# The down product of four feed-forward stages as seven block products in place of eight, with the weight sums and hidden sums on GpSimd

## The chip, the cores and the metric

The kernel runs on one core of a Trainium2 chip. The metric is the device time of one execution in microseconds (us), the median of several runs. Everything is 32-bit floating point: 256 tokens (S) of width 1024 (D).

## The reference, cut to what matters

The program is two transformer layers (each a feed-forward stage, a mixing stage, a second feed-forward stage), then a second kind of mixing stage, then a mixture of 32 experts. The change lies in the four feed-forward stages. Each computes, with 2816 hidden features (F):

```python
h = rmsnorm(x, norm)
hidden = silu(h @ w_gate) * (h @ w_up)     # 256 x 2816
x = x + 0.5 * (hidden @ w_down)            # 2816 x 1024, the down product
```

## The kernel before, in words

**Splits.** Every weight that TensorE multiplies is first split into a high and a low part: ScalarE (ACT) copies a piece of 128x1024 from `raw` to a rounded `whi` (L830), VectorE (DVE) subtracts, `wlo = raw - whi` (L1285). The pieces go through a ring of six slots (`SLOTS`). SyncE fills `raw` by DMA, a batch of three (gate, up, down) per pair of hidden chunks; two batches fit.

**A chunk** is 128 hidden features; a feed-forward stage has 22 of them, in 11 pairs. For each chunk TensorE computes gate and up (eight matmuls of 512 columns, L2125, and eight of 256, L2131, for each of the two), into one of two pairs of PSUM banks (`G_`, `U_`), and the down product of the chunk before (`chunk`, `down`: four outputs `Y`, each three matmuls of 512 columns, L2084 to L2086: high by high, low weights, low hidden).

**A window** turns a chunk's gate and up into hidden values: ACT copies the low half of each bank to `gate_b` and `up_b`, DVE adds (`gate_s`, `up_s`), multiplies the gate by the row scale `rcol` (`gr`, L1383), ACT takes the tanh, DVE forms `sg` (L1385) and `act_f = sg * up_s` (L1391); ACT rounds `act_hi` (L877) and DVE subtracts `act_lo` (L1394). After each window ACT and DVE split three pieces (gate and up two chunks ahead, down one ahead).

```python
                    nc.vector.scalar_tensor_tensor(sg[:, o % 2, :], th[:, o % 2, :], 1.0, gr[:, o % 2, :],
                                                   ALU.add, ALU.mult).then_inc(sg_ready, 1)
```

**GpSimd (POOL)** has nearly nothing to do in a feed-forward stage: one root per stage (L735) and the small DMAs of the next stage.

**The end of a stage.** DVE adds `Y` to `x` (`update_x`, L1363), TensorE transposes `x` (L2102), ACT and DVE scale and split the columns (`hboth`, L838 and L1328), and the next stage's products begin.

The order on each engine is the order of the code of its block; engines wait for each other by semaphores alone.

## Time and profile before

| what | value |
|---|---|
| median of 3 runs | 1618.95 us (1618.14 to 1619.02) |
| profiled execution's own time | 1619.11 us |
| its span, first to last instruction | 1617.2 us |
| TensorE busy | 1482.7 us (92%) |
| VectorE busy | 1004.6 us (62%) |
| ScalarE busy | 702.9 us (43%) |
| GpSimd busy | 67.6 us (4%) |
| share of the chain that ended last: TensorE, DMA, VectorE | 73%, 19%, 4% |

Busy times are over the whole span. The first 970 us hold the four feed-forward and two mixing stages, where TensorE hardly pauses; the last 440 us are the experts, where the weights' DMA sets the pace (0.98 of the DMA engines' time). A busy TensorE counts overlapped matmuls, so the price of a matmul is read from the spacing of starts, not from its own duration.

### The profile page before, as it was taken

What the parts mean: (1) busy time and instruction counts of PE and PEld (TensorE: products, weight loads), DVE (VectorE), ACT (ScalarE), POOL (GpSimd) and SP (SyncE); (2) the same over time, 40 slices, a digit from 0 to 9 for tenths busy, and PEclk for the clock granted to TensorE, in tenths of its full rate; (3) what the DMA queues carried; (4) which work ended last, traced back from release to release, by engine and by line L of the source; (5) the groups of instructions that cost most, each with busy time, mean ns of one, the idle gap of its engine ahead of it and who ended that gap; (6) DMA issues with size and microseconds to landing.
All of it is one profiled execution on the core that took longest, in us unless ns stands there. A gap on an engine that the chain in (4) does not pass through costs nothing.

```text
span 1617.2 us, 28426 instructions
## 1 busy us (share of the span) xinstructions
PE 1482.7 (92%) x10839; PEld 1159.5 (72%) x10840; DVE 1004.6 (62%) x1858; ACT 702.9 (43%) x1216; POOL 67.6 (4%) x88
## 2 busy tenths in 40 slices
PE   9999999999999999999999999999999776666666
PEld 7888888888888888888888889888854333333333
DVE  6777788677777777788677767988743321222122
ACT  6555566555555555666555556856320000000000
POOL 0000040000001000030200000001000000000000
PEclk9999999999999999999999999999999988888788
DMA  9665365365555655363465654454999999999997
GB/s 325 205 206 182 114 236 193 105 218 187 191 185 171 220 181 192 103 234 130 152 208 183 206 182 157 131 182 145 402 395 414 428 431 432 433 425 434 429 433 311
DMA packets 150205, 407.91 MB, mean 252 GB/s; under 512 B 5360, under 2 KB 98912, under 8 KB 140032
## 3 DMA queue, kind: packets, MB, share of 16 engines
q1 hardware_dynamic: 148800, 404.28, 67.6%
q0 software_dynamic: 1344, 2.80, 0.8%
q8 instruction: 41, 0.67, 0.2%
q14 instruction: 20, 0.16, 0.0%
HBM read 406.00 MB, written 1.05 MB: 252 GB/s over the span
## 4 chain that ended last, share of the span: by engine, by line
PE 73%; DMA 19%; DVE 4%; ACT 2%; issue 1%; SPq 0%; DVEq 0%; ACTq 0%
PE bank L2125 20%; DMA expert_gu<-in_exp_gu 18%; PE bank L2131 10%; PE bank L2084 10%; PE bank L2085 10%; PE bank L2086 10%; PE bank L2746 5%; DVE wlo L1285 1%; PE bank L2766 1%; PE bank L2675 1%; DMA raw<-in_ffn_w_up 1%; PE bank L2701 1%; PE bank L2457 0%; ACT whi L830 0%; DVE small L1430 0%
## 5 line engine op out<-in xcount | busy, mean ns | idle before, releaser
L1285 DVE TENSOR_TENSOR wlo<-raw,whi 128x1024 fp32r<-128x1024 f32 (+1 forms) x396 | 449.0, 1182 | 65.2 <-ACT whi L830 65.0
L830 ACT ACTIVATE whi<-raw 128x1024 fp32r<-128x1024 f32 (+1 forms) x396 | 382.7, 1021 | 69.5 <-PE bank L2086 68.1
L2125 PE MATMUL bank<-hboth,whi 128*128 128x512 f32 x1408 | 350.6, 391 | 1.9 <-DVE hboth L1328 1.4
L2125 PEld LDWEIGHTS bank<-hboth,whi 128*128 128x128 f32 x1408 | 258.3, 188 | 53.5 <-issue 2.0
L2746 PE MATMUL bank<-expert_gu,h_e 128*32 128x256 f32 x1984 | 155.4, 481 | 115.1 <-DMA expert_gu<-in_exp_gu 110.3
L2746 PEld LDWEIGHTS bank<-expert_gu,h_e 128*32 128x32 f32 x1984 | 76.7, 137 | 193.1 <-issue 173.5
L2131 PEld LDWEIGHTS bank<-hboth,wlo 128*128 128x128 f32 x1408 | 191.6, 190 | 13.4
L2131 PE MATMUL bank<-hboth,wlo 128*128 128x256 f32 x1408 | 195.7, 282 | 0.0
L2021 DVE SCALAR_TENSOR_TENSOR e_sg<-e_th,bank 128x128 f32<-128x128 f32 x33 | 9.5, 287 | 288.7 <-ACT e_th L1241 288.7
L2084 PE MATMUL bank<-whi,hboth 128*128 128x512 f32 (+2 forms) x384 | 150.3, 391 | 1.4 <-DVE hboth L1328 0.9
L2086 PE MATMUL bank<-whi,hboth 128*128 128x512 f32 (+2 forms) x384 | 146.8, 382 | 0.0
L2085 PE MATMUL bank<-wlo,hboth 128*128 128x512 f32 (+2 forms) x384 | 146.7, 382 | 0.0
L2084 PE MATMUL bank<-whi,act_hi 128*128 128x512 f32 x352 | 138.0, 392 | 0.0
L2085 PE MATMUL bank<-wlo,act_hi 128*128 128x512 f32 x352 | 138.0, 392 | 0.0
L2086 PE MATMUL bank<-whi,act_lo 128*128 128x512 f32 x352 | 137.0, 389 | 0.0
L1241 ACT ACTIVATE e_th<-bank 128x128 f32<-128x128 f32 x33 | 9.2, 278 | 266.6 <-PE bank L2746 266.2
L872 ACT ACTIVATE th<-gr 128x256 f32<-128x256 f32 x88 | 36.8, 418 | 131.6 <-DVE gr L1383 131.6
L2084 PEld LDWEIGHTS bank<-whi,hboth 128*128 128x128 f32 x384 | 72.2, 188 | 17.0 <-issue 3.1
L2086 PEld LDWEIGHTS bank<-whi,hboth 128*128 128x128 f32 x384 | 72.1, 188 | 13.6
L2085 PEld LDWEIGHTS bank<-wlo,hboth 128*128 128x128 f32 x384 | 72.3, 188 | 12.0
L877 ACT ACTIVATE act_hi<-act_f 128x256 fp32r<-128x256 f32 x88 | 36.8, 418 | 91.7 <-DVE act_f L1391 91.7
L2086 PEld LDWEIGHTS bank<-whi,act_lo 128*128 128x128 f32 x352 | 66.1, 188 | 14.4
(392 smaller groups left out, 1779.5 us busy)
## 6 DMA issues: line engine op xcount, KB each, us to landing
expert_gu<-in_exp_gu SPq DMA_DIRECT2D x24, 4096.0 KB, 38.1
expert_dn<-in_exp_dn SPq DMA_DIRECT2D x29, 2048.0 KB, 38.7
raw<-in_ffn_w_gate SPq DMA_DIRECT2D x44, 1024.0 KB, 5.5
raw<-in_ffn_w_up SPq DMA_DIRECT2D x44, 1024.0 KB, 7.4
raw<-in_ffn_w_down SPq DMA_DIRECT2D x44, 1024.0 KB, 4.9
raw<-in_w_in SPq DMA_DIRECT2D x36, 1024.0 KB, 5.2
expert_gu<-in_exp_gu SPq DMA_DIRECT2D x8, 2048.0 KB, 18.6
expert_gu<-in_exp_gu SPq DMA_DIRECT2D x10, 1024.0 KB, 8.5
```

What stands on the lines that cost most here:

```text
L830: nc.scalar.activation(slot_view(whi, slot, src), src, ACT.Copy).then_inc(hi_ready, inc)
L872: nc.scalar.activation(th[:, o % 2, :], gr[:, o % 2, :], ACT.Tanh, scale=0.5).then_inc(th_ready, 1)
L877: nc.scalar.activation(act_hi[:, o % 2, :], act_f[:, o % 2, :], ACT.Copy).then_inc(acthi_ready, 1)
L1285: nc.vector.tensor_tensor(slot_view(wlo, slot, src), src, slot_view(whi, slot, src).bitcast(F32), ALU.subtract).then_inc(lo_ready, inc)
L2084: nc.tensor.matmul(o, sh, mh, start=first, stop=False, skip_group_check=shared)
L2085: nc.tensor.matmul(o, sh, ml, start=False, stop=False, skip_group_check=shared)
L2086: return nc.tensor.matmul(o, sl, mh, start=False, stop=last, skip_group_check=shared)
L2125: nc.tensor.matmul(out_[:], wh[:, k, :], hboth[:, k, :, :], start=k == 0, stop=False, skip_group_check=True)
L2131: ins = nc.tensor.matmul(out_[:, 0:S], wl[:, k, :], hhi[:, k, :], start=False, stop=k == KC - 1, skip_group_check=True)
L2675: ins = nc.tensor.matmul(Y[2 * t + q_ // 2][:, (q_ % 2) * S:(q_ % 2 + 1) * S], give[rows_, t * P:(t + 1) * P], y_sb[rows_, :], start=False ...
L2701: ins = nc.tensor.matmul(bank[6][BS * q_:BS * (q_ + 1), 0:D // Q], take[:, t, :], xn[:, t, q_ * (D // Q):(q_ + 1) * (D // Q)], start=t == ...
L2746: ins = nc.tensor.matmul(bank[4][BS * q_:BS * (q_ + 1), 0:2 * P], h_e[:, c, :], gu(c, q_), start=c == 0, stop=c == KC - 1, tile_position=( ...
```

## The change: what it does

The down product of a pair of chunks is a 2x2 by 2x2 block product (token halves by even and odd chunk; even and odd chunk by column halves of 512). It is now computed with seven products in place of eight, each again three matmuls. For each pair POOL makes four sums of 128x512 blocks of the down weights (`weight_sums`, `last_weight_sum`; two of them in place in `raw`, two in `tt`), and from the windows the hidden values and their sums (`hidden`: `up_r`, the hidden values in `acts`, and four sums of 128x128). ACT and DVE split three pieces of sums per pair (`("s", p, n)`) in place of two pieces of down weights, and round the hidden values (`eo_hi`, `eo_lo`) and their sums (`s_hi`, `s_lo`). Gate and up now have one bank each (4 and 5), since six products P1, P2, P4, P5, P6, P7 accumulate over all pairs in the other banks. The seventh product, P3, runs at the end of the stage over the kept sums of all pairs, with untouched weight blocks that a twelfth batch of DMAs loads again, in six slots (`("e", n)`, `third`); the last pair's own products stand behind two of these slots and ahead of four. The results are combined by ACT (`u_p`), DVE (`w_p`, `v_p`, `product_into`, `finish_rows`) and POOL (the adds to `x`), and the transposes for the next stage come in two groups (`turn`). The row scale `rcol` is now applied to both gate and up. The loops over chunks are written out.

```diff
-BATCH_FFN = F // (2 * P)
+PAIRS = F // (2 * P)
+BATCH_FFN = PAIRS + 1
...
-        act_f = at("act_f", [P, 2, S], 136)
-        act_hi = at("act_hi", [P, 2, S], 138, F32R)
-        act_lo = at("act_lo", [P, 2, S], 140, F32R)
+        acts = at("acts", [P, 2, 8, P], 136)
+        eo_hi = at("eo_hi", [P, 2, 4, P], 144, F32R)
+        eo_lo = at("eo_lo", [P, 2, 4, P], 154, F32R)
+        s_hi = [at(f"s_hi{p}", [P, 3, P], 158 + 1.5 * p if p < 9 else 176 + 1.5 * (p - 9), F32R) for p in range(PAIRS)]
+        s_lo = [at(f"s_lo{p}", [P, 3, P], 206.84375 + 1.5 * p if p < 10 else 190.5, F32R) for p in range(PAIRS)]
+        tt = at("tt", [P, 2, 2, 512], 180)
+        u_p = at("u_p", [P, 512], 104)
+        w_p = at("w_p", [P, 512], 106)
+        v_p = at("v_p", [P, 512], 108)
...
-        G_, U_ = bank[4:8:2], bank[5:8:2]
+        P1, P6, P5, P4, P3, P2, P7 = (bank[n] for n in (0, 1, 2, 3, 4, 6, 7))
...
+        own = []
+        for q_ in range(1, PAIRS):
+            own += [("g", 2 * q_), ("u", 2 * q_), ("s", q_ - 1, 0), ("s", q_ - 1, 1), ("g", 2 * q_ + 1), ("u", 2 * q_ + 1), ("s", q_ - 1, 2)]
+        own += [("e", 0), ("e", 1)] + [("s", PAIRS - 1, n) for n in range(3)] + [("e", 2), ("e", 3), ("e", 4)]
+        FFN_LEN = len(own) + 5
+        FFN_POS = {what: o for o, what in enumerate(own)}
...
+                    if k == PAIRS:
+                        n_ = min(4, PAIRS - 4 * j)
+                        src = wd[l, :, 512:1024].rearrange("(q e p) n -> p q e n", e=2, p=P)[:, 4 * j:4 * j + n_, 1, :]
+                        dst = dst[:, 0:n_ * 512].rearrange("p (q n) -> p q n", n=512)
...
+                def weight_sums(p):
+                    b11, b12, _, b22 = blocks_of(p)
+                    t1, t2 = tt[:, p % 2, 0, :], tt[:, p % 2, 1, :]
+                    gp.wait_ge(raw_landed[(b + p) % 2][2], batch_value(b + p))
+                    if p >= 2:
+                        gp.wait_ge(lo_ready, ffn_pos(i, "s", p - 2, 2) + 1)
+                    V.tensor_tensor(t1, b12, b11, ALU.subtract).then_inc(wsum_made, 1)
+                    gp.wait_ge(wsum_made, 4 * (R + p) + 1)
+                    V.tensor_tensor(t2, b22, t1, ALU.subtract).then_inc(wsum_made, 1)
+                    V.tensor_tensor(b12, b22, b12, ALU.subtract).then_inc(wsum_made, 1)
+                def last_weight_sum(p):
+                    _, _, b21, b22 = blocks_of(p)
+                    gp.wait_ge(wsum_made, 4 * (R + p) + 3)
+                    V.tensor_tensor(b22, tt[:, p % 2, 1, :], b21, ALU.subtract).then_inc(wsum_made, 1)
...
+                    A = acts[:, p % 2, :, :]
+                    gp.wait_ge(window_step, window_done(z, c, "up"))
...
+                    V.tensor_tensor(up_r[:, o, :], up_b[:, o, :], rcol[:], ALU.mult).then_inc(hidden_step, 1)
...
+                    dst = A[:, 2:4, :] if o else A.rearrange("p (a b) c -> p a b c", b=4)[:, :, 0, :]
+                    V.tensor_tensor(dst, sg[:, o, :].rearrange("p (t c) -> p t c", t=T), up_r[:, o, :].rearrange("p (t c) -> p t c", t=T),
+                                    ALU.mult).then_inc(hidden_step, 1)
...
+                    if o == 0:
+                        V.tensor_tensor(A[:, 1, :], A[:, 0, :], A[:, 4, :], ALU.subtract).then_inc(hidden_step, 1)
+                        return
+                    V.tensor_tensor(A[:, 5, :], A[:, 4, :], A[:, 3, :], ALU.add).then_inc(hidden_step, 1)
+                    gp.wait_ge(hidden_step, hidden_made(z, c, "s1"))
+                    V.tensor_tensor(A[:, 6, :], A[:, 5, :], A[:, 0, :], ALU.subtract).then_inc(hidden_step, 1)
+                    gp.wait_ge(hidden_step, hidden_made(z, c, "s2"))
+                    V.tensor_tensor(A[:, 7, :], A[:, 2, :], A[:, 6, :], ALU.subtract).then_inc(hidden_step, 1)
...
+                weight_sums(0)
+                last_weight_sum(0)
+                gp.wait_ge(rcol_ready, rcol_index(i) + 1)
+                hidden(0)
+                for q_ in range(1, PAIRS):
+                    hidden(2 * q_ - 1)
+                    weight_sums(q_)
+                    hidden(2 * q_)
+                    last_weight_sum(q_)
...
+                hidden(2 * PAIRS - 1)
+                for (t, h), add, ready in (((0, 0), u_p, (u_ready, z + 1)), ((1, 0), v_p, (wv_ready, 2 * z + 2)),
+                                           ((1, 1), v_p, (wv_ready, 2 * z + 2)), ((0, 1), w_p, (wv_ready, 2 * z + 1))):
+                    gp.wait_ge(*ready)
+                    half = x[:, t, h * 512:(h + 1) * 512]
+                    V.tensor_tensor(half, half, add[:], ALU.add).then_inc(added_ready, 1)
...
-                    nc.vector.tensor_tensor(act_f[:, o % 2, :], sg[:, o % 2, :], up_s[:, o % 2, :],
-                                            ALU.mult).then_inc(actf_ready, 1)
...
+                for q_ in range(1, PAIRS):
+                    last = q_ == PAIRS - 1
+                    split("g", 2 * q_ + 1)
+                    split("u", 2 * q_ + 1)
+                    low_odd(q_ - 1)
+                    gate(2 * q_)
+                    split("s", q_ - 1, 2)
+                    sigmoid(2 * q_)
+                    low_sums(q_ - 1)
+                    up(2 * q_)
+                    if not last:
+                        split("g", 2 * q_ + 2)
+                        split("u", 2 * q_ + 2)
+                    else:
+                        split("e", 0)
+                    low_even(q_)
+                    if not last:
+                        split("s", q_, 0)
+                    else:
+                        split("e", 1)
+                        split("s", q_, 0)
+                    gate(2 * q_ + 1)
+                    split("s", q_, 1)
+                    sigmoid(2 * q_ + 1)
+                    up(2 * q_ + 1)
+                p = PAIRS - 1
+                split("s", p, 2)
...
+                split("s", p, 2)
+                low_odd(p)
+                low_sums(p)
+                split("e", 2)
+                split("e", 3)
+                split("e", 4)
+                dve.wait_ge(y_ready, ends_of(i) + 2)
+                dve.wait_ge(u_ready, z + 1)
+                product_into(w_p[:], P6, 0.25, u_p[:]).then_inc(wv_ready, 1)
+                dve.wait_ge(split_used, OPEN + ffn_pos(i, "s", p, 0) + 1)
+                dve.wait_ge(wv_ready, 2 * z + 1)
+                product_into(v_p[:], P7, 0.25, w_p[:]).then_inc(wv_ready, 1)
+                split_next(0)
+                dve.wait_ge(y_ready, ends_of(i) + 3)
...
+                def down_first(p):
+                    s0, s1 = ffn_pos(i, "s", p, 0), ffn_pos(i, "s", p, 1)
+                    pe.wait_ge(lo_ready, s0 + 1)
+                    pe.wait_ge(actlo_ready, 3 * (R + p) + 1)
+                    product(P1, *even_odd(p, 0), s0, 0, p == 0, False)
+                    product(P7, *even_odd(p, 1), s0, 1, p == 0, False).then_inc(split_used, 1)
+                    pe.wait_ge(lo_ready, s1 + 1)
+                    pe.wait_ge(actlo_ready, 3 * (R + p) + 2)
+                    product(P2, *even_odd(p, 2), s1, 0, p == 0, False)
+                    product(P4, *even_odd(p, 3), s1, 1, p == 0, False).then_inc(split_used, 1)
...
+                def down_last(p):
+                    s0, s1, s2 = (ffn_pos(i, "s", p, n) for n in range(3))
+                    pe.wait_ge(lo_ready, s2 + 1)
+                    pe.wait_ge(actlo_ready, 3 * (R + p) + 1)
+                    product(P1, *even_odd(p, 0), s0, 0, False, True).then_inc(y_ready, 1)
+                    pe.wait_ge(actlo_ready, 3 * (R + p) + 3)
+                    product(P6, *sums(p, 1), s2, 1, False, True).then_inc(y_ready, 1)
+                    product(P7, *even_odd(p, 1), s0, 1, False, True).then_inc(split_used, 1)
+                    pe.wait_ge(actlo_ready, 3 * (R + p) + 2)
+                    product(P2, *even_odd(p, 2), s1, 0, False, True).then_inc(y_ready, 1)
+                    product(P4, *even_odd(p, 3), s1, 1, False, True).then_inc(split_used, 1)
...
+                def third(n):
+                    pos = ffn_pos(i, "e", n)
+                    pe.wait_ge(lo_ready, pos + 1)
+                    if n == 0:
+                        pe.wait_ge(window_step, window_done(z, 2 * PAIRS - 1, "gate"))
+                    for p in range(2 * n, min(2 * n + 2, PAIRS)):
+                        ins = product(P3, *sums(p, 2), pos, p % 2, p == 0, p == PAIRS - 1)
+                    ins.then_inc(split_used if n < 5 else y_ready, 1)
...
+                first_gate_up()
+                gate_up(1)
+                for q_ in range(1, PAIRS):
+                    gate_up(2 * q_)
+                    down_first(q_ - 1)
+                    gate_up(2 * q_ + 1)
+                    down_second(q_ - 1)
+                for n in range(2):
+                    third(n)
+                down_last(PAIRS - 1)
+                third(2)
+                third(3)
+                turn(i + 1, 0)
+                third(4)
+                third(5)
```

Three places of the instruction order are shown. The first is VectorE in the steady part of a feed-forward stage, before: one chunk (`wlo` are the splits, the rest is the window).

```order
L1381 TENSOR_TENSOR gate_s<-bank,gate_b 128x256
L1383 TENSOR_TENSOR gr<-gate_s,rcol 128x256
L1385 SCALAR_TENSOR_TENSOR sg<-th,gr 128x256
L1388 TENSOR_TENSOR up_s<-bank,up_b 128x256
L1391 TENSOR_TENSOR act_f<-sg,up_s 128x256
L1394 TENSOR_TENSOR act_lo<-act_f,act_hi 128x256
L1285 TENSOR_TENSOR wlo<-raw,whi 128x1024
```

The last row stands three times per chunk. The change has the following on VectorE, from the last window of one pair to the first window of the next, the first half of a pair's loop:

```order
L1505 TENSOR_TENSOR wlo<-raw,whi 128x1024 x2
L1655 TENSOR_TENSOR eo_lo<-acts,eo_hi 128x256
L1629 TENSOR_TENSOR gate_b<-bank,gate_b 128x256
L1631 TENSOR_TENSOR gr<-gate_b,rcol 128x256
L1618 TENSOR_TENSOR wlo<-tt,whi 128x1024
L1638 SCALAR_TENSOR_TENSOR sg<-th,gr 128x256
L1661 TENSOR_TENSOR s_lo_78<-acts,s_hi_67 128x384
L1644 TENSOR_TENSOR up_b<-bank,up_b 128x256
```

The second half has two further gate and up splits, `eo_lo` of the even chunk (L1649), two more splits of sums (L1618) and the other window. The hidden product `act_f` is gone from VectorE; a seventh split and the subtraction of 384 columns have come.

The second place is POOL in one pair of the changed kernel's loop (before, POOL has no instruction there):

```order
L859 TENSOR_TENSOR up_r<-up_b,rcol 128x256
L865 TENSOR_TENSOR acts<-sg,up_r 128x256
L871 TENSOR_TENSOR acts<-acts 128x128
L873 TENSOR_TENSOR acts<-acts 128x128
L875 TENSOR_TENSOR acts<-acts 128x128
L843 TENSOR_TENSOR tt<-raw 128x512
L845 TENSOR_TENSOR tt<-raw,tt 128x512
L846 TENSOR_TENSOR raw<-raw 128x512
L859 TENSOR_TENSOR up_r<-up_b,rcol 128x256
L865 TENSOR_TENSOR acts<-sg,up_r 128x2x128
L869 TENSOR_TENSOR acts<-acts 128x128
L852 TENSOR_TENSOR raw<-tt,raw 128x512
```

All twelve read two operands from SBUF, and the first two, the sums of `acts` and the second weight sum each wait for the one before.

The third place is VectorE at the end of a feed-forward stage of the changed kernel, from the last window to the transposed columns (`hboth`) of the next stage; `x2` and `x3` count equal neighbours:

```order
L1618 TENSOR_TENSOR wlo<-tt,whi 128x1024
L1655 TENSOR_TENSOR eo_lo<-acts,eo_hi 128x256
L1661 TENSOR_TENSOR s_lo_88<-acts,s_hi_77 128x384
L1618 TENSOR_TENSOR wlo<-raw,whi 128x1024 x3
L1591 SCALAR_TENSOR_TENSOR w_p<-bank,u_p 128x512
L1591 SCALAR_TENSOR_TENSOR v_p<-bank,w_p 128x512
L1505 TENSOR_TENSOR wlo<-raw,whi 128x832
L1591 SCALAR_TENSOR_TENSOR x<-bank,x 128x512 x2
L1505 TENSOR_TENSOR wlo<-raw,whi 128x832
L1618 TENSOR_TENSOR wlo<-raw,whi 128x512
```

Where four updates of `x` stood behind the last window before, these splits and combinations stand now.

## Rows read from the trace of the kernel before

**Rows 1.** The page: busy times, and the granted clock in 40 slices.

```profile
PE 1482.7 (92%) x10839; PEld 1159.5 (72%) x10840; DVE 1004.6 (62%) x1858; ACT 702.9 (43%) x1216; POOL 67.6 (4%) x88
...
PEclk9999999999999999999999999999999988888788
```

**Rows 2.** Windows: us, busy PE, PEld, DVE, ACT, POOL (instructions), clock, DMA share, GB/s.

```profile
30.36:196.48 166.12, 166.12 (x878) 143.12 (x878) 121.23 (x185) 90.24 (x144) 3.75 (x7) 1.00 0.60 192
...
1178.00:1617.20 439.20, 312.99 (x4300) 153.64 (x4296) 113.81 (x349) 28.16 (x79) 0.00 (x0) 0.88 0.98 416
```

**Rows 3.** Timeline of TensorE, start and us: one down product; second feed-forward stage, its neighbours.

```profile
49.60 0.40 PE L2084 MATMUL bank<-whi,act_hi 128*128 128x512 f32 x1
...
52.35 1.98 PE L2125 MATMUL bank<-hboth,whi 128*128 128x512 f32 x8
...
307.99 3.87 PE L2125 MATMUL bank<-hboth,whi 128*128 128x512 f32 x16 [0.45 <-DVE hboth L1328]
311.70 2.08 PE L2131 MATMUL bank<-hboth,wlo 128*128 128x256 f32 x16
313.61 0.61 PE L2111 MATMUL bank<-ident,rb 128*128 128x128 f32 x4
313.98 2.09 PE L2125 MATMUL bank<-hboth,whi 128*128 128x512 f32 x8
...
491.29 1.91 PE L2102 MATMUL bank<-ident,x 128*128 128x128 f32 x16
493.65 3.89 PE L2125 MATMUL bank<-hboth,whi 128*128 128x512 f32 x16 [0.45 <-DVE hboth L1328]
```

**Rows 4.** Groups by line and form: busy us, mean ns | idle before.

```profile
L1391 DVE TENSOR_TENSOR act_f<-sg,up_s 128x256 f32<-128x256 f32 x88 | 37.6, 427 | 9.2
L1385 DVE SCALAR_TENSOR_TENSOR sg<-th,gr 128x256 f32<-128x256 f32 x88 | 37.5, 427 | 42.6 <-ACT th L872 42.6
L1388 DVE TENSOR_TENSOR up_s<-bank,up_b 128x256 f32<-128x256 f32 x88 | 37.1, 422 | 42.7 <-ACT up_b L874 42.7
L1363 DVE SCALAR_TENSOR_TENSOR x<-bank,nr,x 128x512 f32<-128x512 f32 x16 | 11.2, 751 | 4.6 <-PE bank L2086 4.6
```

**Rows 5.** VectorE's splits: all of them (ns min/median/max), and three in a row in the timeline.

```profile
L1285 DVE TENSOR_TENSOR wlo<-raw,whi x396: 412/1218/1271, 12.6 to 1164.4; 128x1024 fp32r<-128x1024 f32 x184, 128x832 fp32r<-128x832 f32 x4, 128x384 fp32r<-128x384 f32 x4, 128x256 fp32r<-128x256 f32 x4
...
54.93 3.50 DVE L1285 TENSOR_TENSOR wlo<-raw,whi 128x1024 fp32r<-128x1024 f32 x3 [0.52 <-ACT whi L830]
```

**Rows 6.** GpSimd's instructions by line (ns min/median/max), and its memsets in the timeline.

```profile
L786 POOL TENSOR_TENSOR q_tab<-cos_m,g_q x4: 242/244/245, 203.5 to 683.8; 128x32 f32<-128x32 f32 x4
L786 POOL TENSOR_TENSOR q_tab<-sin_m,g_q x4: 242/636/1031, 204.0 to 684.2; 128x32 f32<-128x32 f32 x4
...
L759 POOL TENSOR_TENSOR g_tab<-axial,g x8: 312/322/548, 803.1 to 805.7; 128x64 f32<-128x64 f32 x8
...
2.47 0.55 POOL L739 MEMSET hboth<- 128x512 f32 x1
...
796.92 1.87 POOL L752 MEMSET g_aT<- 128x1024 f32 x2
```

**Rows 7.** Timeline of VectorE and GpSimd where both work, two places.

```profile
201.95 1.02 DVE L1285 TENSOR_TENSOR wlo<-raw,whi 128x832 fp32r<-128x832 f32 x1
203.93 1.15 DVE L1285 TENSOR_TENSOR wlo<-raw,whi 128x832 fp32r<-128x832 f32 x1
204.17 1.03 POOL L786 TENSOR_TENSOR q_tab<-sin_m,g_q 128x32 f32<-128x32 f32 x1
...
803.05 2.91 POOL L759 TENSOR_TENSOR g_tab<-axial,g 128x64 f32<-128x64 f32 x8 [4.20 <-DMA g<-in_k_norm]
804.67 0.55 DVE L1385 SCALAR_TENSOR_TENSOR sg<-th,gr 128x256 f32<-128x256 f32 x1 [0.48 <-ACT th L872]
805.14 0.41 DVE L1388 TENSOR_TENSOR up_s<-bank,up_b 128x256 f32<-128x256 f32 x1
805.66 0.59 DVE L1391 TENSOR_TENSOR act_f<-sg,up_s 128x256 f32<-128x256 f32 x1
```

616 lines of the change are left out of this document (390 added, 226 removed).

## The prediction

> **What bounds the kernel now.** I read the page first, then the windows, then TensorE's timeline. The page shows TensorE busy for 92% of the span at a granted clock of 1.00 (its 2.4 GHz level) until the experts begin [rows 1]. The windows show it in the stretch that the change touches: in 20 chunks of a feed-forward stage, 166.12 us, TensorE is busy for all 166.12, VectorE for 121.23, ScalarE for 90.24, GpSimd for 3.75 [rows 2]. So a chunk lasts 8.306 us and a pair 16.61, set by TensorE alone; VectorE has 12.12 us of work per pair (73%), ScalarE 9.02, GpSimd none. The reader is to see that matmuls have a price here and that a little more work elsewhere is free, up to the length of the pair. A whole stage, from its first product to the next stage's first product, is 493.65 - 307.99 = 185.66 us [rows 3]; the change touches four.
>
> **TensorE.** Twelve down matmuls start at 49.60 and the next product at 52.35, so one costs 0.229 us [rows 3]. A pair of chunks has 24 before and 21 after. In the loop only 18 are left (the seventh product comes at the end), so TensorE's part of a pair is 16.61 - 6 x 0.229 = 15.24 us. In all 3 x 11 x 4 = 132 matmuls go, 30.2 us. That is the most that the change can bring if TensorE stays the bound.
>
> **VectorE.** Per pair it gets a seventh split, loses two `act_f` and gets the subtraction of 384 columns; the gate and up sums, `gr`, `sg` and two subtractions of 256 stay. Three splits in a row take 3.50 us with a last one of 1.22, so a split costs 1.14 [rows 5]; `act_f` is 0.43 [rows 4]; a column costs (1218 - 412) / 768 = 1.05 ns [rows 5], so 384 columns cost 0.43 + 128 x 1.05 ns = 0.56. The sum is 12.12 + 1.14 - 0.85 + 0.56 = 12.97 us. Alone this hides behind 15.24. **ScalarE** gets a split and a rounding, under 1.14 + 0.56 us more if they cost what VectorE's do: 10.7 at most, hidden, and it would take 4.5 us more to matter.
>
> **GpSimd.** Its twelve instructions per pair have 4 x 512 + 4 x 256 + 4 x 128 = 3584 columns. Nothing of this width with two operands is in the trace. The nearest rows are its multiplications: 242 ns for 32 columns, 312 at least for 64, so 2.19 ns a column [rows 6]. The other end is a memset, which reads nothing: 0.55 us for 512 columns, 1.87 for two of 1024, about 0.8 ns a column [rows 6]. I take 2.19, the row of the same operation: 7.85 us of reading, and some 0.2 us more for each instruction, 10.3 in all. As a queue of its own that too would hide.
>
> **What doesn't hide is that the two share something.** In rows 7 a multiplication of 32 columns on GpSimd, 242 ns elsewhere, starts at 204.17 behind a split that began at 203.93 and takes 1.03 us: it ends only after that split. The split itself took 1.15 us where the same form took 1.02 with GpSimd elsewhere. In the other place, eight GpSimd instructions of 64 columns in a row, VectorE's `sg` takes 0.55 and `act_f` 0.59 us against means of 0.43 [rows 4, 7], while `up_s`, which has one operand in PSUM, takes its usual 0.41. So two instructions that each read two operands from SBUF take turns. On VectorE these are, per pair, 7 splits, 2 `gr`, 2 `sg`, 2 subtractions of 256 and one of 384: 9088 columns, 9.54 us at 1.05 ns. On GpSimd it is everything, 7.85 us. The bounds of a pair follow. From below: both in turn without a gap, 9.54 + 7.85 = 17.4 us. From above: all of VectorE's work and all of GpSimd's reading in turn, 12.97 + 7.85 = 20.8 us. Between them I take 20.8 less the four additions per pair from PSUM (4 x 0.42 [rows 4]), during which GpSimd can read: **19.1 us a pair**, against 16.61 now. It is nearer the upper end because in the new order GpSimd's sums become ready just as VectorE's splits do, and VectorE's gaps between instructions are a tenth of a us.
>
> The Trainium skill (SBUF — State Buffer, section Who interferes with whom) states that a VectorE instruction with two SBUF inputs and a GpSimd instruction that reads SBUF lock each other out for the whole instruction, whichever came first. By that rule the sum stays as it is; the trace agrees in full where VectorE was first, and where GpSimd was first only for 64 columns.
>
> TensorE would then be busy for 15.24 of 19.1 us. In the experts, busy for 313 of 439 us, it was granted 0.88 on the mean [rows 2]; at 0.88 its part would be 17.3 us, still under 19.1, so this costs nothing more.
>
> **Start and end of a stage.** Up to the second chunk's window little changes: 313.98 - 307.99 = 5.99 us [rows 3], then gate and up of a chunk (8.306 - 12 x 0.229 = 5.56) and two window instructions of 0.42, 12.4; now that up has one bank, the second chunk's up waits for the first one's window, some 0.5 us: 12.9. Ten pairs follow. Behind the last window VectorE has, before the next stage can have its first columns, 4 splits (4.56), subtractions (0.99), `w_p`, `v_p` and two updates of `x` (4 x 0.75 [rows 4]), and splits of 832, 832 and 512 columns (2.6): 11.2 us. GpSimd's last five sums (896 columns) and two adds of 512 take 4.2 in turn with it. TensorE's 51 matmuls there (11.7 us) lie beside this. With the last three matmuls and the hand-overs I put the end at 17 us (an estimate from these rows; 12 if nothing is in turn).
>
> The rest costs nothing: 2.9 MB more weights per stage are 15 us at the window's 192 GB/s, beside 180 us in which the DMA engines are 0.60 busy [rows 2]; SyncE's written-out loads wait for the same kind of release; GpSimd's seven DMA issues for the next stage fall where it has no sum to make, and if that cover went they would cost under 4 us a stage.
>
> **Sum.** A stage is 12.9 + 10 x 19.1 + 17 = 220.9 us, 35.2 more than 185.66; four make 141. On the profiled execution's 1619.1 us (0.2 above the median) this gives **1760 us**, with bounds at 17.4 and 20.8 us a pair of 1692 and 1828.
>
> **Rivals.**
>
> *GpSimd's reads are cheap at this width, and TensorE stays the bound (faster).* The place is the loop, the price the column on GpSimd. At a memset's 0.8 ns its reading is 3 us, and VectorE with it 12.97 + 3 - 1.7 = 14.3, under 15.24. A stage is 12.4 + 152.4 + 14.5 = 179.3, 6.4 less; four give 1594 us. It decides where a pair is as long as now makes the stage: 15.8 us, which is 4.5 us of reading or 1.26 ns a column. For it speaks that fixed parts weigh heavily in instructions of 32 and 64 columns; against it that both slopes of the trace with two operands lie far above. The Trainium skill (GPSIMD Engine Reference, section Elementwise — side-by-side cycle accounting) has 4497 ns for an addition of 2048 fp32 columns, an estimate of 2.2 ns a column, which speaks against this rival too; no run here shows that width.
>
> *Only GpSimd waits, VectorE hardly does.* The delays of VectorE in rows 7 are 0.12 to 0.17 us; if a long GpSimd instruction lets VectorE in between its columns, VectorE keeps near 13 us and only the chain through GpSimd grows. Then a pair is about 16 us (15.24 and some waits for late sums), a stage 12.4 + 160 + 15 = 187.4, and the kernel 1626 us. Against it: in rows 7 GpSimd, once waiting, got its turn only at the end of a split, so turns seem to be whole instructions.
>
> **How the numbers follow.** The turns (1692 to 1828, likeliest 1760) get 0.67: four rows of this trace show them in both directions. Only GpSimd waiting (about 1626) gets 0.10, the cheap reads 0.23 (1584 with an end of 12 us, to 1614 with 17 and a pair of 15.5). A measurement of this kernel tells 0.2% from no change. Slower by more: 0.67 + 0.08 = 0.75; faster by more 0.21; the same 0.04. The range of 8 in 10 reaches from the cheap reads' 1594 to 1800: about 0.11 is left out below and 0.08 above. The forecast's own range is 1692 to 1828.
>
> **What would show it.** Right: in the changed profile's loop a pair of about 19 us; VectorE's splits well above 1.22 us on the mean, with single ones of 2 us and more behind `tt<-raw` on GpSimd; GpSimd's sums of 512 columns at 1.2 us and up; TensorE idle some 20% of the loop, waiting for `wlo` and for the window; additions from PSUM unchanged at 0.42. Wrong: splits still at 1.22 while GpSimd is busy, or GpSimd's 512 columns in 0.6 us, with TensorE busy throughout at 15.2 us a pair. If the end of a stage is off by more than 3 us, that term failed, not the loop.

## The result, and the profile after

The changed kernel takes **1851.45 us** (median of 4 runs, 1848.57 to 1852.05), the one before 1618.89 (1618.14 to 1619.02): a ratio of 1.143, 95% interval 1.141 to 1.145. The forecast was slower, 1760 us, with bounds at 1692 and 1828 and a range of 8 in 10 up to 1800; the measured time lies above all of them. The direction held, and so did the main mechanism, turns between VectorE and GpSimd; the size is short by 91 of 233 us.

The page of the changed kernel (busy us, share of the span, instructions; then the granted clock in 40 slices):

```profile
span 1849.2 us, 27974 instructions
...
PE 1541.2 (83%) x10707; PEld 1184.3 (64%) x10708; DVE 1268.4 (69%) x1894; ACT 774.3 (42%) x1332; POOL 753.3 (41%) x632
...
PEclk9989999999998899998999999999999998888888
```

Against [rows 1] TensorE's share falls from 92 to 83%, GpSimd's rises from 4 to 41%, and VectorE is busy for 264 us more. The windows view gives six pairs of the second feed-forward stage, from one gate sum on VectorE (L1629) to the twelfth behind it (columns as in [rows 2]):

```profile
423.97:542.91 118.94, 102.17 (x492) 85.54 (x492) 102.36 (x110) 59.22 (x97) 91.02 (x72) 0.92 0.49 160
```

A pair is 118.94 / 6 = 19.82 us, 16.61 before. No engine fills it: VectorE is busy for 17.06, TensorE for 17.03, GpSimd for 15.17. What VectorE's and GpSimd's time is made of shows in the groups by line and form of that stretch (busy us, mean ns | idle before them, and what ended it):

```profile
L1505 DVE TENSOR_TENSOR wlo<-raw,whi 128x1024 fp32r<-128x1024 f32 x24 | 39.3, 1676 | 0.0
L1618 DVE TENSOR_TENSOR wlo<-raw,whi 128x1024 fp32r<-128x1024 f32 x13 | 15.8, 1219 | 0.0
L1638 DVE SCALAR_TENSOR_TENSOR sg<-th,gr 128x256 f32<-128x256 f32 x12 | 11.6, 969 | 0.0
L1661 DVE TENSOR_TENSOR s_lo<-acts,s_hi 128x384 fp32r<-128x384 f32 x6 | 9.9, 1646 | 0.0
...
L1649 DVE TENSOR_TENSOR eo_lo<-acts,eo_hi 128x256 fp32r<-128x256 f32 x6 | 6.2, 1036 | 9.7 <-ACT eo_hi L1040 9.7
L1629 DVE TENSOR_TENSOR gate_b<-bank,gate_b 128x256 f32<-128x256 f32 x13 | 5.4, 417 | 0.0
...
L1655 DVE TENSOR_TENSOR eo_lo<-acts,eo_hi 128x256 fp32r<-128x256 f32 x6 | 2.6, 426 | 6.5 <-ACT eo_hi L1045 6.5
...
L859 POOL TENSOR_TENSOR up_r<-up_b,rcol 128x256 f32<-128x256 f32 x12 | 20.2, 1683 | 24.6 <-DVE up_b L1644 24.6
L865 POOL TENSOR_TENSOR acts<-sg,up_r 128x256 f32<-128x256 f32 x12 | 19.2, 1599 | 0.9
L843 POOL TENSOR_TENSOR tt<-raw 128x512 f32<-128x512 f32 x6 | 13.7, 2280 | 0.0
...
L852 POOL TENSOR_TENSOR raw<-tt,raw 128x512 f32<-128x512 f32 x6 | 7.7, 1278 | 0.0
```

The same split takes 1219 ns in one place and 1676 in another; `sg`, 427 before [rows 4], takes 969; the subtraction of 384 columns, priced at 0.56 us, takes 1.65. The gate sum, which reads one operand from PSUM, keeps its 417. On GpSimd 256 columns take 1.6 us and 512 between 1.28 and 2.28. The second thing to see stands behind the bar: VectorE is idle for (9.7 + 6.5) / 6 = 2.7 us per pair, always in front of `eo_lo`. The timeline (start, length) shows one run of turns:

```profile
451.60 1.40 DVE L1618 TENSOR_TENSOR wlo<-tt,whi 128x1024 fp32r<-128x1024 f32 x1
451.88 2.28 POOL L843 TENSOR_TENSOR tt<-raw 128x512 f32<-128x512 f32 x1
452.93 1.52 DVE L1638 SCALAR_TENSOR_TENSOR sg<-th,gr 128x256 f32<-128x256 f32 x1
454.24 1.36 POOL L845 TENSOR_TENSOR tt<-raw,tt 128x512 f32<-128x512 f32 x1
454.37 1.65 DVE L1661 TENSOR_TENSOR s_lo<-acts,s_hi 128x384 fp32r<-128x384 f32 x1
```

GpSimd starts at 451.88 behind a split and ends at 454.16; `sg`, 0.42 us of work, starts at 452.93 and ends only behind it, at 454.45. The Trainium skill (Perfetto Trace Analysis, section GPSIMD Engine Instruction) advises to time GpSimd by the distance of starts and not by the length shown. The trace agrees that the length is not the work: of the 2.28 us shown 1.28 are work (what 512 columns take where nothing is in turn, L852 above) and 1.0 is waiting. The distance to the next start, 454.24 - 451.88 = 2.36, holds that waiting as well.

Where the 232 us went, by first products (from the trace; the forecast had +35.2 for each line):

| From the first product of | before | after | difference |
|---|---|---|---|
| stage 1 to that of stage 2 | 295.45 | 353.09 | +57.6 |
| stage 2 to that of stage 3 | 185.66 | 239.19 | +53.5 |
| stage 3 to that of stage 4 | 295.00 | 357.93 | +62.9 |
| stage 4 to the first expert product | 400.36 | 459.88 | +59.5 |

The rest, before stage 1 and in the experts, is 1.6 us shorter. Stage 2 itself is 21.97 us to the end of the second chunk's window, 198.4 for ten pairs and 18.8 to the next first product; the forecast had 12.9, 191 and 17. The start shows in the timeline of that stage, whose first product stands at 365.08:

```profile
369.50 1.29 POOL L843 TENSOR_TENSOR tt<-raw 128x512 f32<-128x512 f32 x1
369.56 1.25 DVE L1560 TENSOR_SCALAR nr<-nr 128x2 f32<-128x2 f32 x1 [0.59 <-POOL nr L791]
...
370.80 1.42 DVE L1564 COPY rb<-nr 128x128 f32<-128x128 f32 x2
...
372.13 4.54 DVE L1505 TENSOR_TENSOR wlo<-raw,whi 128x1024 fp32r<-128x1024 f32 x2
...
372.27 0.71 PE L2432 MATMUL bank<-ident,rb 128*128 128x128 f32 x4 [1.40 <-DVE rb L1564]
...
378.77 0.58 PE L2447 MATMUL bank<-hboth,whi 128*128 128x512 f32 x1 [2.99 <-DVE up_b L1644]
```

An instruction of two columns takes 1.25 us beside GpSimd's first sum, two splits take 4.54 where two undisturbed ones take 2.36; so TensorE waits 1.4 us for the row scale, and the second chunk's up product 3 us for the first window. Before, VectorE's last splits ahead of the second window and that window's up sum stood at (first product 307.99):

```profile
319.24 3.50 DVE L1285 TENSOR_TENSOR wlo<-raw,whi 128x1024 fp32r<-128x1024 f32 x3 [0.52 <-ACT whi L830]
...
324.35 0.42 DVE L1388 TENSOR_TENSOR up_s<-bank,up_b 128x256 f32<-128x256 f32 x1
```

So the second window ended 16.78 us behind the first product already before, not 12.4.

### The profile page after: what moved, and what is told of

Its sections match the earlier page's. It is cut to its first block, busy times and chain, and to the rows that moved or that the text cites. A ratio compares the mean times of both kernels' runs of the same rounds, so it can differ in the third digit from the quotient of the medians.

```text
span 1849.2 us, 27974 instructions
## 1 busy us (share of the span) xinstructions
PE 1541.2 (83%) x10707; PEld 1184.3 (64%) x10708; DVE 1268.4 (69%) x1894; ACT 774.3 (42%) x1332; POOL 753.3 (41%) x632
## 3 DMA queue, kind: packets, MB, share of 16 engines
HBM read 417.54 MB, written 1.05 MB: 226 GB/s over the span
## 4 chain that ended last, share of the span: by engine, by line
POOL 30%; PE 26%; DVE 18%; DMA 17%; issue 5%; ACT 3%; SPq 0%; POOLq 0%; DVEq 0%; ACTq 0%
DMA expert_gu<-in_exp_gu 14%; POOL up_r L859 7%; POOL acts L865 7%; DVE wlo L1618 6%; PE bank L2405 5%; POOL tt L843 5%; PE bank L2407 5%; PE bank L2406 5%; PE bank L3121 4%; DVE wlo L1505 3%; POOL tt L845 3%; DVE eo_lo L1649 2%; DMA expert_dn<-in_exp_dn 2%; POOL raw L846 2%; POOL acts L875 2%
## 5 line engine op out<-in xcount | busy, mean ns | idle before, releaser
L2447 PE MATMUL bank<-hboth,whi 128*128 128x512 f32 x1408 | 395.8, 428 | 131.2 <-DVE gate_b L1629 104.7
L1505 DVE TENSOR_TENSOR wlo<-raw,whi 128x1024 fp32r<-128x1024 f32 (+4 forms) x308 | 428.4, 1427 | 22.4 <-ACT whi L964 22.3
L964 ACT ACTIVATE whi<-raw 128x1024 fp32r<-128x1024 f32 (+4 forms) x308 | 300.9, 1018 | 79.4 <-PE bank L2407 76.2
L859 POOL TENSOR_TENSOR up_r<-up_b,rcol 128x256 f32<-128x256 f32 x88 | 144.2, 1639 | 184.6 <-DVE up_b L1644 184.6
L2453 PEld LDWEIGHTS bank<-hboth,wlo 128*128 128x128 f32 x1408 | 207.8, 205 | 16.6
L1618 DVE TENSOR_TENSOR wlo<-raw,whi 128x1024 fp32r<-128x1024 f32 x112 | 140.9, 1267 | 3.6 <-ACT whi L1010 3.6
L865 POOL TENSOR_TENSOR acts<-sg,up_r 128x256 f32<-128x256 f32 x88 | 133.0, 1512 | 6.9
L1040 ACT ACTIVATE eo_hi<-acts 128x256 fp32r<-128x256 f32 x44 | 18.3, 417 | 253.7 <-POOL acts L869 242.1
L1010 ACT ACTIVATE whi<-raw 128x1024 fp32r<-128x1024 f32 x112 | 114.0, 1028 | 0.0
L843 POOL TENSOR_TENSOR tt<-raw 128x512 f32<-128x512 f32 x44 | 96.4, 2190 | 5.7 <-DMA raw<-in_ffn_w_down 5.7
L1649 DVE TENSOR_TENSOR eo_lo<-acts,eo_hi 128x256 fp32r<-128x256 f32 x44 | 43.1, 979 | 74.3 <-ACT eo_hi L1040 74.3
L2405 PEld LDWEIGHTS bank<-whi,hboth 128*128 128x128 f32 x384 | 73.5, 191 | 23.0 <-DVE wlo L1505 8.3
## 6 DMA issues: line engine op xcount, KB each, us to landing
expert_gu<-in_exp_gu SPq DMA_DIRECT2D x8, 2048.0 KB, 16.8
```

What stands on the lines that cost most here:

```text
L843: V.tensor_tensor(t1, b12, b11, ALU.subtract).then_inc(wsum_made, 1)
L859: V.tensor_tensor(up_r[:, o, :], up_b[:, o, :], rcol[:], ALU.mult).then_inc(hidden_step, 1)
L865: V.tensor_tensor(dst, sg[:, o, :].rearrange("p (t c) -> p t c", t=T), up_r[:, o, :].rearrange("p (t c) -> p t c", t=T), ALU.mult).then_in ...
L964: nc.scalar.activation(slot_view(whi, slot, src), src, ACT.Copy).then_inc(hi_ready, inc)
L1505: nc.vector.tensor_tensor(slot_view(wlo, slot, src), src, slot_view(whi, slot, src).bitcast(F32), ALU.subtract).then_inc(lo_ready, inc)
L1618: nc.vector.tensor_tensor(slot_view(wlo, pos, src), src, slot_view(whi, pos, src).bitcast(F32), ALU.subtract).then_inc(lo_ready, 1)
```

## Experiments

Pair lengths below are over the same six pairs of stage 2, from each run's windows; "start" is stage 2's first product to the end of the second chunk's window.

| Run | start | pair | first product to next stage's | time |
|---|---|---|---|---|
| before | 16.8 | 16.61 | 185.7 | 1618.9 |
| the change | 22.0 | 19.82 | 239.2 | 1851.5 |
| e1_sums_one_column | 19.0 | 16.87 | 205.9 | 1721.6 |
| e3_sums_as_fills | 18.2 | 16.87 | 205.0 | 1717.6 |
| e7_hidden_one_column | 20.6 | 17.15 | 208.3 | 1736.8 |
| e2_gpsimd_one_column | 19.4 | 15.16 | 185.9 | 1647.0 |
| e10_even_later | 20.9 | 19.68 | 236.5 | 1840.3 |
| e6_sums_on_vector | 18.3 | 19.16 | 228.9 | 1814.3 |
| e11_vector_sums_even_later | 18.3 | 18.11 | 217.7 | 1768.9 |
| e12_vector_sums_in_gap | 18.3 | 18.43 | 221.4 | 1782.7 |
| e4_sums_behind_row_scale | 20.7 | 19.82 | 237.0 | 1848.1 |
| e9_seventh_behind | 22.0 | 19.82 | 240.4 | 1854.1 |
| e8_idle_products | 21.1 | 19.84 | 238.6 | 1848.2 |

Each experiment is a single run; the kernel before took 1617.0 to 1618.7 beside them. The four runs of the change spread over 3.5 us, so a total that differs from its 1851.5 by no more than that (e4, e9, e8) shows nothing by itself. Three runs fill tiles on GpSimd at the head of each stage, in place of values that they don't form: e1 `tt`, e7 `acts`, e2 both. In stages 2 to 4 these fills hold VectorE's row factors (shown below), so the start is too long by 1.4 us in e1 and e7 and by 3.1 us in e2; the first fill of e3 costs 0.5 us in the same way.

### Do the two engines take turns, and at what price?

GpSimd is given work in the kernel before, where nothing waits for it:

```diff
+z, many = kind_index(i), (48, 48, 72, 72)
...
+for n in range(many[z]):
...
+    if z == 0:
+        ins = nc.gpsimd.tensor_tensor(o[:, 0:512], load_in[:, 0, :], load_in[:, 1, :], ALU.subtract)
+    elif z == 1:
+        ins = nc.gpsimd.tensor_copy(o[:, 0:512], load_in[:, 0, :])
+    elif z == 2:
+        ins = nc.gpsimd.memset(o, 0.0)
+    else:
+        ins = nc.gpsimd.tensor_tensor(o[:, 0:256], load_in[:, 0, 0:256], load_in[:, 1, 0:256], ALU.subtract)
```

> The kernel before, with work on GpSimd that nobody waits for, back to back from the start of each feed-forward stage: in stage 1 48 subtractions of 512 columns with two operands, in stage 2 48 copies of 512 columns (one operand), in stage 3 72 fills of 1024 columns, in stage 4 72 subtractions of 256 columns. VectorE has seven two-input instructions per chunk (5.1 us) and two with one operand in PSUM (0.8); a chunk is 8.306 us. Turns of whole instructions: in stage 1 each of the seven is followed by one of GpSimd's 1.27 us, a chunk becomes 12 to 15 us while the work lasts, some seven chunks, and the stage 25 to 45 us longer; in stage 4 a chunk becomes 10 to 11 us for some ten chunks, 15 to 30 us in all; fills cost nothing (under 2 us); a copy with one operand costs as much per instruction as it lasts if it takes turns too. VectorE instructions with an operand in PSUM stay at 0.42 us everywhere. If instead the loss in the changed kernel came only through waits for GpSimd's results, all four stages stay within 1 us of 185.7.

The four stages grew by 28.3, 5.7, 0.0 and 4.2 us (1657.9 in all). Groups by line and form in the loaded stretches of the four stages, VectorE's splits and additions from PSUM ahead of GpSimd's load:

```profile
L1303 DVE TENSOR_TENSOR wlo<-raw,whi 128x1024 fp32r<-128x1024 f32 x12 | 26.5, 2262 | 0.2 <-ACT whi L848 0.2
...
L1399 DVE TENSOR_TENSOR gate_s<-bank,gate_b 128x256 f32<-128x256 f32 x4 | 1.6, 410 | 0.0
...
L775 POOL TENSOR_TENSOR load_out<-load_in 128x512 f32<-128x512 f32 x29 | 51.0, 1796 | 0.0
...
L1303 DVE TENSOR_TENSOR wlo<-raw,whi 128x1024 fp32r<-128x1024 f32 x12 | 18.1, 1560 | 0.5
...
L777 POOL COPY load_out<-load_in 128x512 f32<-128x512 f32 x41 | 39.1, 1004 | 0.0
...
L1303 DVE TENSOR_TENSOR wlo<-raw,whi 128x1024 fp32r<-128x1024 f32 x26 | 30.3, 1219 | 4.2 <-ACT whi L848 4.2
...
L779 POOL MEMSET load_out<- 128x1024 f32 x72 | 64.7, 957 | 0.1
...
L1303 DVE TENSOR_TENSOR wlo<-raw,whi 128x1024 fp32r<-128x1024 f32 x31 | 47.6, 1587 | 5.2 <-ACT whi L848 5.2
...
L781 POOL TENSOR_TENSOR load_out<-load_in 128x256 f32<-128x256 f32 x71 | 88.6, 1287 | 0.0
```

Splits that follow each other start 1.14 us apart alone. Beside subtractions of 512 columns they start 2.24 apart (34.43 and 36.67 in stage 1), beside 256 columns 1.69 (853.43 and 855.12), beside copies 1.55 (360.30 and 361.85), beside fills 1.14. The three splits and GpSimd's subtractions of stage 1 stand in the timeline so (equal neighbours merged):

```profile
31.95 8.18 POOL L775 TENSOR_TENSOR load_out<-load_in 128x512 f32<-128x512 f32 x4
32.29 6.68 DVE L1303 TENSOR_TENSOR wlo<-raw,whi 128x1024 fp32r<-128x1024 f32 x3
```

So a GpSimd instruction takes out of VectorE's time, while VectorE has splits queued, 1.10 us at 512 columns with two operands, 0.55 at 256, 0.41 for a copy of 512, and nothing for a fill: **2.15 ns a column** with two operands (the forecast's 2.19), 0.8 with one. The expectation for stage 4 (15 to 30 us) missed: there the short instructions fall into VectorE's gaps, a chunk took 8.69 us, and only what lies above TensorE's 8.31 counts.

The Trainium skill (SBUF — State Buffer, section Who interferes with whom) states that a VectorE instruction with two SBUF inputs contends with a GpSimd instruction that reads SBUF, and not with one that only writes. The fills agree: 72 of them left the split at 1219 ns. The runs below show that this is a matter of two inputs: a VectorE instruction with one input does wait for a fill.

### What of GpSimd's work makes the pair long?

Three runs take parts of it away. Sums of one column:

```diff
-V.tensor_tensor(t1, b12, b11, ALU.subtract)
+V.tensor_tensor(t1[:, 0:1], b12[:, 0:1], b11[:, 0:1], ALU.subtract)
...
```

> GpSimd's four weight sums per pair work on one column instead of 512; the splits read the unsummed blocks, so the products of the down part are those of other blocks. Everything else, waits included, stays. Turns (two-input VectorE instructions and GpSimd's reads exclude each other): per pair VectorE's two-input work is 11.1 us and GpSimd's now 4.8 instead of 9.9 (undisturbed 1.27, 0.73 and 0.46 us), so a pair falls from 19.85 to between TensorE's 15.3 and 16.3 us, the splits' mean from 1.50 to under 1.35 us, and the start of a stage from 21.5 us (first product to the second chunk's window) to about 15, because nothing reads beside the row factors and first splits any more: 1650 to 1690 us in all. Rival, TensorE's lower clock (it drops to its 1.2 GHz level some 35 times in the feed-forward stages) holds the pair: then the pair stays above 18 us and the total above 1780. Rival, the order of the last pair's products and the end of the stage carry the loss: the pair may fall, but the total stays above 1780.

Sums as fills:

```diff
-V.tensor_tensor(t1, b12, b11, ALU.subtract)
+V.memset(tt[:, p % 2, :, :], 0.5)
...
```

> Each of the four weight sums of a pair becomes a fill of 1024 columns with a constant: it writes twice as many columns as the sum, reads nothing, and takes about 0.94 us of GpSimd, against 1.27 for an undisturbed sum and 2.19, 1.37, 1.59 and 1.35 for the sums in the profile. The down products are those of constants. Turns of readers: a fill does not take part, so VectorE's splits fall to 1.25 to 1.35 us on the mean, and the pair is 15.5 to 17.5 us with GpSimd still busy for some 9 us of it: 1650 to 1730 us. Only GpSimd's own length and the chain through it count: 3.8 us of fills in the place of 5.1 us of sums keep the pair at 18.5 or more, and the total above 1800. If a fill excludes VectorE as a reader does, the splits keep about 1.5 us and the pair stays above 18.5.

All twelve instructions on one column, the sums as above and the hidden values so:

```diff
-V.tensor_tensor(up_r[:, o, :], up_b[:, o, :], rcol[:], ALU.mult)
+V.tensor_tensor(up_r[:, o, 0:1], up_b[:, o, 0:1], rcol[:, 0:1], ALU.mult)
...
```

> All twelve GpSimd instructions of a pair work on one column per block (sums of weights, hidden products and their sums), so the hidden values are not formed; GpSimd's four additions to x at the end of a stage stay. All other engines do the same instructions. Turns: nothing is left to take turns with, VectorE's splits are back at 1.22 us, TensorE bounds the pair at 15.2 to 15.6 us, the start is about 13 us and the end 14 to 17: a stage of 181 to 186 us, and 1590 to 1625 us in all; this is also what the 132 removed products are worth. If latency through GpSimd's chain and hand-overs matters and not the shared reading, the fixed part of twelve small instructions (some 0.2 to 0.3 us each, 3 us) keeps the pair at 16.5 or more. If TensorE's lower clock holds the pair, it stays above 18.

And this last edit without the one on the sums:

> The complement of the run with one-column sums: the sums keep their 512 columns, the eight hidden instructions per pair on GpSimd work on one column per block (the hidden values are not formed). Pair 15.04 with nothing on GpSimd, 16.89 with the hidden products alone, 19.85 with both. If the reading just adds up, by columns: 2048 of 3584 columns, a pair of 17.5 to 18.2 us and 1755 to 1790 us in all. If the hidden products cost mainly because they stand in the chain from the window to TensorE, and the sums only where they push splits back, the sums alone can lie in VectorE's free time: 12.97 + 2048 x 2.15 - 1.7 = 15.7 us, and 1670 to 1700 us.

Windows of six pairs, of the run with fills and of the run with one column in all twelve instructions:

```profile
382.73:483.93 101.20, 93.33 (x492) 78.82 (x492) 81.40 (x110) 58.88 (x97) 71.32 (x72) 1.00 0.56 187
```

```profile
356.93:447.86 90.93, 90.93 (x490) 78.56 (x489) 76.18 (x109) 60.82 (x97) 36.15 (x72) 1.00 0.63 209
```

Six pairs that begin later in that second run are:

```profile
378.36:470.16 91.80, 91.80 (x494) 79.26 (x493) 76.37 (x109) 61.58 (x97) 36.21 (x73) 1.00 0.61 204
```

Fills keep GpSimd busy for 71.32 / 6 = 11.9 us of a pair, one-column sums for 10.8 (64.56 / 6), and the pair is 16.87 in both: it is the reading that counts, not GpSimd's length. With one column to read, TensorE is busy throughout, and a pair is 15.16 in its first window and 91.80 / 6 = 15.30 in the later one, in which every pair is equally long (forecast 15.24); VectorE's work is 76.18 / 6 = 12.70 (forecast 12.97). Sums alone make the pair 2.0 us longer than 15.16, hidden products alone 1.7, both together 4.66. That is more than the two apart, but TensorE's length hides the first 2.5 us of whatever is added to VectorE's 12.70: counted from 12.70, hidden products alone add 4.17, sums alone 4.45 and both 7.12, less than the two apart. In the runs with 16.87 neither TensorE (15.6) nor VectorE (13.6, its turns included) is busy throughout, so a wait holds the pair there. The pair with one-column sums lies 0.6 above its 15.3 to 16.3 and the time 32 above its 1690, the pair with sums alone is below 17.5: columns don't just add up.

The total of the run with one column everywhere is the surprise: **with next to nothing read by GpSimd the kernel still takes 1647 us**, 28 more than before, although 132 products are gone. By the ends of the windows ten pairs take 150.5 us against 161.9, so the four loops gain 45. Of what takes this back, 6 us are the experts' (434.4 us from their first product, 434.8 in the other run without hidden values, 426 to 429 elsewhere; it may be that rows are routed otherwise, which wasn't tried). The rest lies at the edges: each end, from the last window to the next first product, is 9 us longer (16 against 6.8), what follows it (the two mixing stages, and the stretch up to the experts) 6 to 7 us longer from that first product on, and the starts 12 us in sum (17.8, 19.4, 23.9, 19.4 against 16.8 to 17.8). Most of these 12 are the run's own two fills, as the head of its stage 2 shows:

```profile
316.16 1.80 POOL L880 MEMSET tt<- 128x2048 f32 x1
316.24 3.48 DVE L1563 TENSOR_SCALAR nr<-nr 128x2 f32<-128x2 f32 x1 [0.59 <-POOL nr L791]
...
317.90 1.80 POOL L881 MEMSET acts<- 128x2048 f32 x1
```

In the run with the sums on VectorE (below), which has neither fills nor sums on GpSimd there, the same instruction takes 0.17 us:

```profile
362.44 0.17 DVE L1535 TENSOR_SCALAR nr<-nr 128x2 f32<-128x2 f32 x1 [0.59 <-POOL nr L791]
```

The first window of stage 2 ends 12.40 us behind the first product with the fills and 9.29 in the other run, so the 28 us hold some 9 (an estimate: 3.1 in each of stages 2 to 4) that the change doesn't have. The 6 us behind an end show in TensorE's timeline of the changed kernel behind stage 1:

```profile
249.72 0.35 PE L2405 MATMUL bank<-whi,hboth 128*128 128x416 f32 x1
...
254.23 1.03 PE L2423 MATMUL bank<-ident,x 128*128 128x128 f32 x8
258.60 0.46 PE L2405 MATMUL bank<-whi,hboth 128*128 128x416 f32 x1 [3.34 <-DVE wlo L1505]
```

The first product of the next stage (249.72) comes before the second half of `x` is turned (254.23), where all transposes stood ahead of it before [rows 3]; then TensorE is idle for 3.34 us behind that half's columns and a split. The mark "next stage's first product" moved ahead of work that it used to follow. No run undid the halving of the transposes, so its price is read from the traces alone.

### Is the rest of the pair work, or a queue?

```diff
-high_even(q_)
 split("s", q_, 0)
 gate(2 * q_ + 1)
+high_even(q_)
```

(on ScalarE; `low_even` on VectorE likewise)

> Nothing is left out, and GpSimd's and VectorE's reading stays the same, column for column. The rounding of an even chunk's hidden values on ScalarE and its remainder on VectorE, which TensorE needs only in the next pair, move behind the pair's first weight split and the odd chunk's gate: while these two wait for GpSimd's hidden sums (1.6 us per pair on VectorE, 5.5 on ScalarE), the gate's copy and sum no longer stand behind them. If the pair is the plain sum of work in turns (VectorE's and GpSimd's, as in the prediction), the order changes nothing: 19.7 to 19.9 us and 1845 to 1855 us. If the part of the pair above that sum is a wait at the head of two in-order queues for a result that the turns delayed, the pair falls by 0.8 to 1.7 us, to 18.1 to 19.1, and the total to 1770 to 1820 us.

1840.3 us, a pair of 19.68, 0.14 less over these six (0.26 over ten): between the two expectations and nearer the first. VectorE's idle time fell from 2.76 to 1.65 us a pair, but its busy time, waiting for turns included, rose from 17.06 to 18.03. The wait was taken away and the turns took its place. So the other limit was moved:

```diff
-V.tensor_tensor(t1, b12, b11, ALU.subtract).then_inc(wsum_made, 1)
+nc.vector.tensor_tensor(t1, b12, b11, ALU.subtract).then_inc(wsum_made, 1)
...
+weight_sums(q_)
+last_weight_sum(q_)
 split("g", 2 * q_ + 1)
```

> The four weight sums of a pair move from GpSimd to VectorE, where a two-input column costs 1.05 ns instead of 2.15: VectorE, already the fullest engine beside TensorE, gets 4 x 0.58 = 2.3 us more per pair, GpSimd keeps 4.8 us of hidden products. Turns: VectorE's own work is 12.97 + 2.3 = 15.3 us and the reading on GpSimd 1536 x 2.15 = 3.3, less 1.7 for the four additions from PSUM: a pair of 16.9 to 17.6 us, 2.3 to 3 us shorter although the fuller engine got the work, and 1725 to 1755 us in all. Rival, VectorE's load as such is the bound and GpSimd relieves it: the pair grows to 21 us or more, the total above 1890.

Then this edit and the later rounding together:

> Two earlier edits together: the weight sums on VectorE (alone 19.19 us a pair, where 16.9 to 17.6 was expected) and the even chunk's rounding behind the odd chunk's gate (alone 19.58). VectorE was idle for 2.3 us of the 19.19, so a floor by work is far below: VectorE undisturbed 12.70 + 4 x 0.59 = 15.06 us, reading on GpSimd 1536 x 2.15 = 3.3, less 1.66 beside the additions from PSUM = 16.7. If the pair is held by the chain window, hidden values, rounding, next split, the later rounding frees it: 17.2 to 18.6 us, 1725 to 1790 us in all. If by turns alone, the gain of the later rounding is again under 0.4 us: 18.8 or more, over 1795.

Alone, the sums on VectorE gave a pair of 19.16, not the 16.9 to 17.6 expected, and 1814.3 us; VectorE's queue of that run waits as before:

```profile
L1624 DVE TENSOR_TENSOR eo_lo<-acts,eo_hi 128x256 fp32r<-128x256 f32 x6 | 2.6, 426 | 9.7 <-ACT eo_hi L1015 9.7
```

Both edits together give 18.11 and 1768.9 us, 1.7 us a pair where the two alone give 0.14 and 0.66; the same groups in that run:

```profile
L1624 DVE TENSOR_TENSOR eo_lo<-acts,eo_hi 128x256 fp32r<-128x256 f32 x6 | 2.6, 426 | 0.1
```

So there were two limits of nearly the same length: the turns, and a ring that the turns stretch: a window gives GpSimd its hidden values, their rounding stands at the head of ScalarE's and VectorE's queues, and the next window's gate waits behind it. Taking one away shows little until the other goes. It is the best version found, 83 us better than the change and 150 worse than before. Its pair is still 1.4 us above the floor of 16.7; why stays open. In it, VectorE's sums at another place:

```diff
-weight_sums(q_)
-last_weight_sum(q_)
 split("g", 2 * q_ + 1)
...
 gate(2 * q_)
+weight_sums(q_)
+last_weight_sum(q_)
 split("s", q_ - 1, 2)
```

> As the run before, but VectorE makes the sums of a pair behind the even chunk's gate, where GpSimd has just finished the last chunk's hidden values and waits for the next window, instead of beside GpSimd's hidden products. VectorE's and GpSimd's columns are the same. If what counts is that two readers meet, they meet less and the pair is 0.5 us or more shorter than in the run before, down to the floor of 16.7; if the window's length counts, in which the sums now stand, the pair is longer by up to 2.3 us.

18.43, 0.3 longer: the window's length counted more than who meets whom, the second expectation at a small size.

### The edges and the clock

```diff
-weight_sums(0)
-last_weight_sum(0)
 gp.wait_ge(rcol_ready, rcol_index(i) + 1)
+weight_sums(0)
+last_weight_sum(0)
```

> Only the place of pair 0's four weight sums on GpSimd changes: behind the wait for the row scale instead of in front of it. In the profile the row factors and their copies on VectorE took 1.25 and 1.42 us beside the sums (0.2 and 0.43 before), and the two splits behind them 2.31 each, so the row scale came 3.6 us late and the first window with it. Turns: these go, the second chunk's window ends 2 to 4 us earlier than 21.8 us after the stage's first product, though the splits of pair 0's sums then come later, and four stages give 5 to 15 us: 1836 to 1846 us; the pair stays at 19.85. Rival: the start is long for another reason (one bank for up, the chain through the window): no change, 1849 to 1853.

The start of stages 2 and 4 is 1.2 us shorter, that of stage 1 0.4 longer; 1848.1 us against a lowest run of 1848.6 of the change. The order of this one place is worth 1 us a stage at most, not the 5 to 15 us in all that were expected: the first window of stages 2 and 4 comes 3.2 us earlier, but the second one follows it 2.0 us later. GpSimd now makes the first chunk's hidden values behind the sums, and VectorE waits 3.64 us for their rounding in stage 2 (1.60 in the change).

```diff
-for n in range(2):
-    third(n)
 down_last(PAIRS - 1)
+third(0)
+third(1)
 third(2)
```

(on TensorE; the splits of these slots on ScalarE and VectorE likewise)

> The first two of the seventh product's six slots move behind the last pair's products, on all three engines that work in that order, so that all six slots come last: 12 matmuls that TensorE did while it waited for the last pair's hidden values now come when it has other work. If the order at the end matters, the time from the last window to the next stage's first product grows by those 12 x 0.229 = 2.7 us a stage: 1856 to 1866 us. If the end is set by GpSimd's last hidden sums and the additions to x behind them and TensorE has room, nothing changes: 1847 to 1853 us.

1854.1 us; a stage is 0.7 to 1.4 us longer, half of what 12 products cost. The place of the seventh product's slots is worth 3 to 5 us in all and carries nothing of the loss.

```diff
+idle_products(6)
 gate_up(2 * q_)
```

> TensorE gets 12 more products of 512 columns per pair, from a tile of zeros, added to a bank of the down products before they are started or as zeros (six ahead of each chunk's gate product, 2.75 us per pair of the 4.6 in which it was idle), and ten ahead of the second chunk's up product of a stage, so that it is busier. Turns: the pair is set by VectorE and GpSimd and stays between 19.8 and 20.4 us whatever the granted clock; the total is 1845 to 1880. Rival, the lower granted clock (260 us of the run at the 1.2 GHz level, 145 of them in the feed-forward stages) is a cost: if the busier TensorE keeps its full clock the pair falls below 19.5 and the total below 1840.

The page of that run (granted clock in 40 slices):

```profile
PEclk9999999999999999999999999999999998888888
```

In the changed kernel TensorE was granted its 1.2 GHz level for 34 to 41 us of stages 2 and 3; with these products 7 us are left, and the pair stays (19.84). The start of stages 2 and 4 gains 0.9 us, the whole 3.2, which is within the spread of the change's runs. For the pair the lower clock was a consequence of TensorE's idle time, not a cause of its length.

## Why the prediction was right and wrong

Of the 91 us that the forecast is short, 39 are in the starts of the four stages, 31 in their pairs, 4 in their ends and 19 in what follows an end, to which the sum gave nothing; the rest of the kernel is 1.6 us shorter. The steps one by one:

- **TensorE's part (15.24 us a pair), VectorE's work (12.97), GpSimd's 2.19 ns a column, additions from PSUM untouched**: right; measured 15.16 to 15.30, 12.70, 2.15, and 415 to 417 ns. The turns of whole instructions held in both directions.
- **The pair, "between them I take ... 19.1"**: 19.82, inside its bounds of 17.4 and 20.8; over ten pairs 7.4 us a stage, 31 in all with stage 4's 8.3. The step that failed is "VectorE's gaps between instructions are a tenth of a us". VectorE is idle for 2.76 us a pair, waiting for hidden values whose rounding stands at the head of its queue. In exchange VectorE waits only 17.06 - 12.70 = 4.4 us a pair for turns, not the 6.1 of the sum. Two errors that partly cancel; only e10, e6 and e11 together show them apart.
- **The start, 12.9 us**: the largest miss, 39 us in all. Measured 21.8, 22.0, 25.0 and 22.0. The step that failed is to work the second chunk's window out from TensorE's products. 4 to 5 us a stage stood in the trace of before: the same mark lies there at 16.8 to 17.8, since the first windows follow VectorE's chain of three splits and a window, 7.5 us a chunk. Before, this cost nothing, because TensorE had work queued behind it. The change added 22 us more over the four starts. In e6, where GpSimd makes no sums there, the first window of stages 2 and 4 ends 9.29 us behind the first product, exactly as before, and that of stage 3, which follows a feed-forward stage and its halved transposes, at 13.3, 4.0 later. In the change they end at 13.6, 16.6 and 13.6: turns beside pair 0's sums cost these stages 3.3 to 4.3 us each, and in all four the second window comes another 0.85 later.
- **The end, 17 us**: right for the mark chosen, 17.4 to 18.8, but partly by luck: with next to nothing in turn (e2) it is still 15.6 to 16.0, where the prediction had 12, so turns make 2 to 3 us of it and not 5. And what follows it was not priced: the two mixing stages are 6.0 and 6.9 us longer behind the halved transposes, the stretch behind stage 4 6.1. The sentence that an end off by more than 3 us would be that term's failure looked at the wrong place.
- **The clock "costs nothing more"**: right for the pair (19.84 us with the clock held up, 19.82 without, e8), though it fell to 0.92 in the loop.
- **"GpSimd's reads are cheap", 1594 us and 0.23**: the rival is refuted by its price (2.15 ns), and its time was wrong in itself. With one column read (e2) the kernel takes 1641 without the experts' share, some 1632 without the 9 us of that run's own fills (the estimate above), and not 1594: the rival carried the same short start and the same unpriced beginning of the next stage, and its end of 14.5 is 16. So nothing in the profile supported a gain of this size, and the low end of the range and most of the chance for faster rested on an unchecked sum of edges.
- **"Only GpSimd waits", 1626**: refuted; VectorE's splits rose to 1676 ns.

## What to carry to other kernels

Where work moves to GpSimd, count the columns that it reads beside VectorE's two-input columns as one queue, at about 2.15 ns (two operands) or 0.8 (one) against VectorE's 1.05: moving a sum from VectorE to GpSimd doubles its price. Then follow the ring that the delayed result closes; the pair was longer than the sum of turns because a result that nobody needed yet stood at the head of two in-order queues. And check a stage model against the trace at hand first: a start term that misses the kernel before by 4 us will miss the one after by more, and an edge saved in one stage may only move into the next. What an experiment puts in the place of the work that it leaves out must be checked as well: two fills made a start 3.1 us longer here.

## What the runs showed of the hardware

- A GpSimd copy takes turns too, at 0.41 us for 512 columns, while 72 fills of 1024 columns in a row cost VectorE's splits nothing (1219 ns each).
- VectorE instructions with a single small input wait as well: 1.25 us for two columns of row factors, 1.42 for two copies of 128 that took 0.36 before. They wait for a fill too, which an instruction with two inputs does not: 3.48 us for two columns beside two fills of 2048 (e2), 1.75 beside one (e1, e7), 0.90 beside one of 1024 (e3), 0.17 with GpSimd idle (e6); each ended with the last fill. The prediction had confined turns to instructions with two operands. The Trainium skill (SBUF — State Buffer, section Who interferes with whom) lists `tensor_scalar` and `copy` among those that can take the shared ports; the trace agrees.
- Where both have work queued they alternate: in stage 1 of the load run three splits and three subtractions of 512 columns took turns one by one, 2.24 us a round, and neither got two in a row.
